# Two of twelve weight blocks of each half tile multiplied unsplit in fp32; projections issued in parts; the last tile's scaling and the final reads of the sums moved

## What was changed

In each half tile block 6 of `w_gate_up` and block 2 of `w_down` are no longer rounded and subtracted. TensorE multiplies them from the ring in plain fp32 with unsplit rows (`X32`, `A32`, which ScalarE copies from PSUM), into the upper 64 rows of the same sums; the slot is refilled when TensorE is done with it (`pe_chunk`). The neighbouring `hi` and `lo` count for two. In the attention a projection is issued in parts: its first two of eight steps ahead of the next unit's scores, more of it after them, and, where a unit has only one, the last three steps after `middle`. In the tail VectorE scales the last tile's result by weight and `gt2` in one instruction (ScalarE and GpSimd did it), SyncE reads `acc` into a buffer `AC3` with plain DMAs, and VectorE adds it; ScalarE does a square root ahead of time.

```diff
...
 HALVES = E // 2
+WHOLE_GU, WHOLE_DN = 6, 2
 MAX_TILES = 1 + HALVES + T * TOPK // (HALF + 1)
...
         AC2 = at("AC2", 96, [P, NT, D])
+        AC3 = at("AC3", 64, [P, NT, D])
         GF = at("GF", 112, [P, D])
...
         FOLD0 = at("FOLD0", 13, [P, P])
+        X32 = at("X32", 13.5, [P, HALF])
+        A32 = at("A32", 13.75, [P, 2, HALF])
...
                 load_gu(0, k % RING, k)
-            with sp.Fori(0, last_tile) as i:
+            def body(i, m):
                 e = sp.value_load(TILE_E[0:1, bass.ds(i, 1)], min_val=0, max_val=E - 1)
...
                 for k in range(CHUNKS):
...
-                    sp.wait_ge(lo_done, i * CHUNKS + (GU + k - RING + 1))
+                    if (is_half(m) and k == WHOLE_GU - GU + 2) or (is_half(m - 1) and k == WHOLE_DN + 2) \
+                            or (is_half(m + 1) and k == WHOLE_GU + RING):
+                        sp.wait_ge(pe_chunk, i * CHUNKS + (GU + k - RING + 1))
+                    else:
+                        sp.wait_ge(lo_done, i * CHUNKS + (GU + k - RING + 1))
                     if k < GU:
...
                         load_dn(e, (GU + k) % RING, k - GU)
...
+            for i in range(2):
+                body(i, i)
+            with sp.Fori(2, HALVES - 2) as i:
+                body(i, 2)
+            for i in range(HALVES - 2, HALVES + 2):
+                body(i, i)
+            with sp.Fori(HALVES + 2, last_tile) as i:
+                body(i, HALVES + 2)
             i = last_tile
...
             sp.dma_start(GF[:], rep(g_final, D)).then_inc(misc_in, 16)
+            sp.wait_ge(all_added, 1)
+            for t in range(NT):
+                sp.dma_start(AC3[:, t, :], acc[t * P:(t + 1) * P, :]).then_inc(rows_in[t], 16)
             for t in range(NT):
...
-            def project(job):
+            def project(job, first=0, last=8):
...
                 n = JOBS.index(job)
                 kind, what = job
-                if n >= 2:
+                if n >= 2 and first == 0:
                     before = JOBS[n - 2]
...
                 col %= PIECE
-                pe.wait_ge(win_in[WIN.index(w)], 16)
+                if first == 0:
+                    pe.wait_ge(win_in[WIN.index(w)], 16)
                 if kind == "qk":
-                    for k in range(C):
+                    for k in range(first, last):
                         mm = pe.matmul(PS[:, 6 + n % 2, :], w[:, k, col:col + P], HT[:, k, :],
...
                     _, width, _, t0, tiles = what
-                    for t in range(tiles):
-                        for k in range(C):
-                            mm = pe.matmul(PS[:, 6 + n % 2, t * width:(t + 1) * width],
-                                           HT[:, k, (t0 + t) * P:(t0 + t + 1) * P], w[:, k, col:col + width],
-                                           start=(k == 0), stop=(k == C - 1))
-                mm.then_inc(proj_done, 1)
+                    for m in range(first * tiles, last * tiles):
+                        t, k = m // C, m % C
+                        mm = pe.matmul(PS[:, 6 + n % 2, t * width:(t + 1) * width],
+                                       HT[:, k, (t0 + t) * P:(t0 + t + 1) * P], w[:, k, col:col + width],
+                                       start=(k == 0), stop=(k == C - 1))
+                if last == 8:
+                    mm.then_inc(proj_done, 1)
...
             for u in range(len(UNITS)):
+                jobs = UNIT_JOBS[u]
+                if jobs:
+                    project(jobs[0], 0, 2)
                 if u + 1 < len(UNITS):
                     scores(u + 1)
-                jobs = UNIT_JOBS[u]
                 if jobs:
-                    project(jobs[0])
+                    project(jobs[0], 2, 8 if len(jobs) > 1 else 5)
                 if u == 11:
...
                 middle(u)
-                if len(jobs) > 1:
-                    project(jobs[1])
+                if jobs:
+                    project(jobs[-1], 0 if len(jobs) > 1 else 5, 8)
                 if 11 <= u < 14:
...
+            def whole_gu(i, k):
+                s = GU + k
+                pe.wait_ge(ring_in[s % RING], i * 32 + 16 * (s // RING + 1))
+                for g in range(4):
+                    mm = pe.matmul(PS[0:HALF, 2 + g, :], X32[:], RINGB[:, s % RING, g * 512:(g + 1) * 512],
+                                   start=False, stop=False, skip_group_check=True)
+                mm.then_inc(pe_chunk, 1)
...
+            def whole_dn(i, q):
+                s = 2 * GU + q
+                pe.wait_ge(ring_in[s % RING], i * 32 + 16 * (s // RING + 1))
+                for r in range(2):
+                    for g in range(2):
+                        o = r * D + g * 512
+                        mm = pe.matmul(PS[0:HALF, 6 + g, :], A32[:, r, :], RINGB[:, s % RING, o:o + 512],
+                                       start=False, stop=False, skip_group_check=True)
+                mm.then_inc(pe_chunk, 1)
...
             def fold_y(tile):
...
                 for k in range(GU):
-                    (gu_chunk_half if next_half else gu_chunk)(i * CHUNKS + (GU + k), k)
+                    if next_half and k == WHOLE_GU:
+                        whole_gu(i, k)
+                    else:
+                        (gu_chunk_half if next_half else gu_chunk)(i * CHUNKS + (GU + k), k)
                     if k == 1 and before_half:
...
                 for q in range(DN):
-                    (dn_chunk_half if half else dn_chunk)(i * CHUNKS + (2 * GU + q), q)
+                    if half and q == WHOLE_DN:
+                        whole_dn(i, q)
+                    else:
+                        (dn_chunk_half if half else dn_chunk)(i * CHUNKS + (2 * GU + q), q)
                     if q == 0 and next_half:
...
-            def hi(i, k):
+            def hi(i, k, count=1):
...
                     act.wait_ge(pe_chunk, i * CHUNKS + (s - BUFS + 1))
-                act.activation(WH[:, b, :], RINGB[:, slot, :], ACT.Copy).then_inc(hi_done, 1)
+                act.activation(WH[:, b, :], RINGB[:, slot, :], ACT.Copy).then_inc(hi_done, count)
...
                 act.wait_ge(act_turned, n)
+                if rows == HALF:
+                    act.activation(A32[:], PSF[:, 0:D].rearrange("p (j m) -> p j m", j=C)[:, 2 * WHOLE_DN:2 * WHOLE_DN + 2, 0:HALF],
+                                   ACT.Copy, scale=1.0 / ALPHA)
                 act.activation(AH[:, :, 0:rows], PSF[:, 0:D].rearrange("p (j m) -> p j m", j=C)[:, :, 0:rows], ACT.Copy,
...
                 act.wait_ge(rows_turned, n)
+                if rows == HALF:
+                    act.activation(X32[:], PSF[:, WHOLE_GU * P:WHOLE_GU * P + HALF], ACT.Copy)
                 act.activation(dst[:, :, 0:rows], PSF[:, 0:D].rearrange("p (j m) -> p j m", j=C)[:, :, 0:rows], ACT.Copy
...
                 for k in range(4, 7):
-                    hi(i, k)
+                    if not (next_half and k == WHOLE_GU):
+                        hi(i, k, 2 if next_half and k == WHOLE_GU - 1 else 1)
                 if before_half:
...
                 for k in range(8, 11):
-                    hi(i, k)
+                    if not (half and k == GU + WHOLE_DN):
+                        hi(i, k, 2 if half and k == GU + WHOLE_DN - 1 else 1)
                 if next_half:
...
             act.activation(DWT[:], PS[0:E, 0, :], ACT.Copy).then_inc(dense_kept, 1)
-            act.wait_ge(pe_chunk, i * CHUNKS + CHUNKS)
-            act.wait_ge(y_free, i + 1)
-            act.wait_ge(weight_ready, i + 1)
-            act.activation(Y[:], PSF[:, 6 * 512:8 * 512], ACT.Copy, scale=WC[:, 0:1]).then_inc(y_kept, 1)
+            act.activation(rs, rs, ACT.Sqrt)
             for t in range(NT):
-                act.wait_ge(rows_in[t], 16)
+                act.wait_ge(base_ready, t + 1)
                 act.activation(FJ[:, t, :], AC2[:, t, :], ACT.Square,
...
                     add_rows(7)
-                for job in UNIT_JOBS[u][0:1]:
-                    keep(job)
+                if len(UNIT_JOBS[u]) > 1:
+                    keep(UNIT_JOBS[u][0])
                 if 3 <= u < 11:
                     add_chunk(12 + u - 3)
-                for job in UNIT_JOBS[u][1:]:
+                for job in UNIT_JOBS[u][-1:]:
                     keep(job)
...
-            def lo(i, k):
+            def lo(i, k, count=1):
...
                 v.tensor_tensor(WL[:, b, :], RINGB[:, slot, :], WH[:, b, :].bitcast(F32), ALU.subtract
-                                ).then_inc(lo_done, 1)
+                                ).then_inc(lo_done, count)
...
                 for k in range(4, 8):
-                    lo(i, k)
+                    if not (next_half and k == WHOLE_GU):
+                        lo(i, k, 2 if next_half and k == WHOLE_GU - 1 else 1)
                 (keep_turned_half if half else keep_turned)(i + 1)
                 for k in range(8, 11):
-                    lo(i, k)
+                    if not (half and k == GU + WHOLE_DN):
```

(39 more changed lines are left out.)

## The program it belongs to

```python
def moe_ffn(h, w_router, b_router, w_gate_up, b_gate_up, w_down, b_down):
    ...                                  # T = 512 tokens, D = D_FF = 1024
    logits = jnp.dot(hf, w_router, preferred_element_type=jnp.float32) + b_router.astype(jnp.float32)
    top_logit, top_e = lax.top_k(logits, TOP_K)                  # 4 of 32 experts
    weights = jax.nn.softmax(top_logit, axis=-1).astype(h.dtype)
    ...                                  # assignments sorted by expert, in blocks of one expert
    def expert_block(args):
        xb, e = args
        gu = xb @ w_gate_up[e] + b_gate_up[e]                    # [1024, 2048]
        gate = jnp.minimum(gu[:, :D_FF], SWIGLU_LIMIT)
        up = jnp.clip(gu[:, D_FF:], -SWIGLU_LIMIT, SWIGLU_LIMIT)
        act = (up + 1.0) * gate * jax.nn.sigmoid(SWIGLU_ALPHA * gate)
        return act @ w_down[e] + b_down[e]                       # [1024, 1024]
    ...
    out = jnp.zeros((n_tok, D), h.dtype).at[row_tok].add(ys * row_w[:, None])

def reference(x, c, ...):
    c_act = jax.nn.silu(c)
    for l in range(DEPTH):               # DEPTH = 1
        mod = (c_act @ w_mod[l] + b_mod[l])[:, None, :]
        sh1, sc1, gt1, sh2, sc2, gt2 = jnp.split(mod, 6, axis=-1)
        h = rms_norm(x, g_norm_mix[l]) * (1.0 + sc1) + sh1
        x = x + gt1 * token_mixer(h, w_in[l], w_out[l], g_group[l], swa_sinks[l], rel_bias)
        h = rms_norm(x, g_norm_ffn[l]) * (1.0 + sc2) + sh2
        x = x + gt2 * moe_ffn(h, w_router[l], b_router[l], w_gate_up[l], b_gate_up[l],
                              w_down[l], b_down[l])
    return rms_norm(x, g_final)
```

## Baseline

| what | value |
|---|---|
| time, median of 3 runs | 1628.98 us (1626.0 to 1630.77) |
| the profiled execution: time | 1632.13 us |
| its span in the profile | 1630.4 us |
| its mean granted clock of TensorE | 0.927 of full |
| TensorE busy (matmul) | 1420.0 us, 87% |
| VectorE busy | 1367.1 us, 84% |
| ScalarE busy | 1023.1 us, 63% |
| GpSimd busy | 675.6 us, 41% |
| read from HBM, whole span | 478.02 MB |

### Its profile

One profiled execution on the slowest core, in us unless ns is written; L12 is line 12 of the kernel. 1 busy time (PEld: TensorE's weight loads), 2 busy tenths in 40 slices (PEclk: granted clock), 3 DMA queues, 4 the chain that ended last, 5 costly groups with the idle time before them and its releaser, 6 DMA issues.

```text
span 1630.4 us, 18303 instructions
## 1 busy us (share of the span) xinstructions
PE 1420.0 (87%) x5904; PEld 1070.7 (66%) x5904; DVE 1367.1 (84%) x1001; ACT 1023.1 (63%) x818; POOL 675.6 (41%) x314
## 2 busy tenths in 40 slices
PE   3998887897698788888888878999999999999984
PEld 2654554445576666666666656788888888888862
DVE  5434356765789999999999999999999999999983
ACT  2142322402287888888788887777777777777761
POOL 1010000000224656677567665564454544455541
PEclk8899999997698889998899989999999999999996
DMA  9902113044489999999999999999999999999965
GB/s 382 360 9 78 51 52 133 13 155 181 145 335 349 379 380 376 375 381 382 387 379 375 386 390 381 361 358 387 396 384 390 377 374 370 385 381 382 375 231 136
DMA packets 106685, 493.20 MB, mean 303 GB/s; under 512 B 11852, under 2 KB 21944, under 8 KB 72796
## 3 DMA queue, kind: packets, MB, share of 16 engines
q1 hardware_dynamic: 97352, 466.18, 73.7%
q0 software_dynamic: 8976, 26.22, 6.7%
q10 hardware_dynamic: 324, 0.36, 0.1%
HBM read 478.02 MB, written 20.22 MB: 306 GB/s over the span
## 4 chain that ended last, share of the span: by engine, by line
PE 49%; DVE 29%; issue 11%; DMA 5%; ACT 3%; SPq 2%; POOL 1%; DVEq 0%; POOLq 0%; ACTq 0%
PE PS L728 21%; DVE WL L1463 21%; PE PS L770 9%; PE PS L523 4%; PE PS L680 3%; PE PS L618 2%; PE PS L529 1%; DMA MBC<-in_w_mod 1%; PE PS L576 1%; DMA RINGB<-in_w_gate_up 1%; PE PS L588 1%; DVE UC L1472 1%; PE PS L719 1%; PE PS L777 1%; DVE GC L1471 1%
## 5 line engine op out<-in xcount | busy, mean ns | idle before, releaser
L1463 DVE TENSOR_TENSOR WL<-RINGB,WH 128x2048 fp32r<-128x2048 f32 x396 | 993.3, 2556 | 38.0 <-ACT WH L1001 37.0
L1001 ACT ACTIVATE WH<-RINGB 128x2048 fp32r<-128x2048 f32 x396 | 752.1, 1914 | 222.1 <-PE PS L728 105.0
L738 PE MATMUL PS<-WH,XH 128*128 128x512 f32 x512 | 228.0, 445 | 79.4 <-DVE WL L1463 76.3
L738 PE MATMUL PS<-WL,XH 128*128 128x512 f32 x512 | 222.3, 434 | 0.0
L728 PE MATMUL PS<-WH,XH 128*128 128x512 f32 x512 | 201.6, 394 | 6.4 <-DVE WL L1463 6.4
L728 PE MATMUL PS<-WH,XL 128*128 128x512 f32 x512 | 200.0, 391 | 0.0
L728 PE MATMUL PS<-WL,XH 128*128 128x512 f32 x512 | 199.8, 390 | 0.0
L1651 POOL TENSOR_TENSOR Y<-Y,GT 128x1024 f32<-128x1024 f32 (+1 forms) x33 | 123.7, 3750 | 159.1 <-ACT Y L1042 99.5
L738 PEld LDWEIGHTS PS<-WH,XH 128*128 128x128 f32 x512 | 107.6, 210 | 122.6 <-DVE WL L1463 90.0
L1670 POOL TENSOR_TENSOR UC<-UC,SG 128x1024 f32<-128x1024 f32 (+1 forms) x33 | 135.1, 4093 | 78.4 <-ACT SG L1012 34.0
L1640 POOL CAST TOKC<-TOKF 128x1 int32 (+1 forms) x34 | 36.8, 1083 | 250.2 <-PE PS L719 250.2
(11 more groups left out here) (306 smaller groups left out, 2004.2 us busy)
## 6 DMA issues: line engine op xcount, KB each, us to landing
RINGB<-in_w_gate_up SPq DMA_DIRECT2D x264, 1024.0 KB, 8.6
RINGB<-in_w_down SPq DMA_DIRECT2D x132, 1024.0 KB, 7.4
WIN<-in_w_in SPq DMA_DIRECT2D x3, 3072.0 KB, 24.4
MBC<-in_w_mod SPq DMA_DIRECT2D x4, 2048.0 KB, 19.9
MBR<-in_w_mod SPq DMA_DIRECT2D x8, 1024.0 KB, 17.3
MB<-in_w_mod SPq DMA_DIRECT2D x8, 1024.0 KB, 5.3
WOUT<-in_w_out SPq DMA_DIRECT2D x1, 4096.0 KB, 12.7
acc<-ZERO POOLq DMA_DIRECT2D x1, 2560.0 KB, 18.7
```

What stands on the lines that cost most here:

```text
L738: mm = pe.matmul(PS[:, 2 + g, :], XH[:, k, :], ws[:, b, g * 512:(g + 1) * 512], start=(k == 0 and n == 0), stop=False, skip_group_check=True)
L1001: act.activation(WH[:, b, :], RINGB[:, slot, :], ACT.Copy).then_inc(hi_done, 1)
L1463: v.tensor_tensor(WL[:, b, :], RINGB[:, slot, :], WH[:, b, :].bitcast(F32), ALU.subtract).then_inc(lo_done, 1)
```

## Expected

VectorE was taken to set the pace in the sixteen half tiles. Half tiles 37 us, tail 5 and projections 3 gave 1629 - 45 = 1584 us, put at 1586 for coupling of ring, clock and engines; range 1568 to 1609.

## Timing with the edit

The kernel now needs 1.0% less time.

The changed kernel takes 1612.57 us (median of 4 runs, 1609.58 to 1614.69) against 1629.88 us for the kernel before beside it. The ratio is 0.9895 with a 95% interval of 0.9867 to 0.9922: 17 us faster, where 44 were forecast. Some executions of a kernel run some per cent slower at a lower granted clock; all medians and ratios here are of the others.

A forecast was written before the change was run, and what follows sets the result against it.

The forecast's parts named there:

- the attention: Attention before the tiles: parts of projections fill short gaps of TensorE, 3 us gained, marked uncertain.
- TensorE's wait was taken to vanish: Half tiles: TensorE's tile without its wait 29.3 us, with whole blocks 32.5 or about 30; 32.2 taken, 37 us gained.
- The prices: Half tiles: two subtractions fewer save VectorE 5.3 us; two whole blocks at 3.4 us instead of 1.8 add 3.2 to TensorE.
- late slots: Half tiles: late slots starve the ring, TensorE stays at low clock; half tile 36 us, kernel 1645 us; chance of slower 0.04.
- the DMA's floor: Half tiles: from 379 GB/s there and 418 early in the kernel, the DMA needs at least about 31.3 us each.
- VectorE did set the pace before: Half tiles before the change: VectorE sets the pace, busy 479.22 of 480 us, about 34.5 us a half tile.
- The fp32 products: Whole blocks on TensorE: a plain fp32 product of 512 columns costs 0.86 us, a whole block 3.4 us.
- The tail: End of kernel: GpSimd's gating (2.36 us) goes, accumulating reads become plain, VectorE's additions partly refill the time; 5 us gained.

## Review

### Why the prediction was wrong: the half tiles gave nothing and the attention gave 15 us

The kernel became 17 us faster (1629.88 to 1612.57 us, ratio 0.9895). The forecast was 44 us, to 1586 us with a range from 1568 to 1609: the direction was right, the size was not, and neither was the place.

**The main cause of the measured gain is the attention.** The first tile of the experts starts at 411.3 us instead of 426.3, 15.0 us earlier, and in the code ahead of it only the projections in parts and the order of VectorE's copies were changed. With the two blocks split, rounded and subtracted again, and only the attention and the tail changed, the ratio was 0.987 (0.983 to 0.991): the whole gain. The forecast gave the attention 3 us, for parts of projections that fill short gaps of TensorE. The reason was right and the term was mis-sized: no sum of the gaps stood behind it. In the trace of before TensorE idled 32.7 of the 232 us from 100 to 332 us, in many waits of at most 2.5 us, most of them for copies of VectorE and ScalarE; after the change the same work (199 us) has 17.9 us of idle time in it. In one unit near 250 us the copy stood in VectorE's queue behind the copy of the whole projection and eight other pieces; that unit took 15.0 us, and takes 12.0 now. The two edits of the attention (parts on TensorE, order on VectorE) were not run apart.

**The step that failed: TensorE's wait was taken to vanish.** The forecast took two subtractions off VectorE (5.3 us of 34.5), added 3.2 us for the two unsplit, or whole, blocks to the 29.3 us of TensorE's work, and let the half tile go to 32.2 us, 37 us in all. The half tile stayed at 34.3 us. The stretch from 560 to 1040 us ends 44 us past the start of the first full tile before the change, and 58 us past it after. So these are the windows of fourteen half tiles alone, from the start of tile 3 to that of tile 17, before and after (us, busy us of TensorE's matmuls, its weight loads, VectorE, ScalarE and GpSimd, granted clock, DMA share, GB/s), and what TensorE and VectorE waited for after:

```profile
515.32:996.11 480.79, 402.00 (x1654) 311.76 (x1653) 478.23 (x225) 400.06 (x254) 312.54 (x112) 0.90 1.00 382
...
501.81:981.95 480.14, 434.76 (x1654) 281.98 (x1652) 408.60 (x196) 353.22 (x252) 263.19 (x112) 0.96 0.99 380
```

```profile
PE PS L763 <- DVE WL L1516: 42.6, 40, 2.3
PE PS L828 <- POOL UC L1730: 2.3, 1, 2.3
...
DVE WL L1516 <- ACT WH L1050: 71.9, 33, 6.1
```

The prices were near: TensorE's recorded busy time rose from 402.00/14 = 28.7 to 434.76/14 = 31.1 us a tile, at a granted clock of 0.96 instead of 0.90, and a whole block takes 3.65 us where 3.4 were forecast. But TensorE's idle time, 5.6 us a tile before, was still 3.2 us, nearly all of it waits for subtractions, and 31.1 and 3.2 are the old 34.3 us again. VectorE's freed time (two subtractions, 5.3 us) turned into idle time: 71.9/14 = 5.1 us a tile.

Where that idle time stands is seen in one tile, in the timelines of ScalarE, VectorE and TensorE, with what ended the idle time in brackets. First two rows of the kernel before, then the kernel after:

```profile
648.50 5.50 ACT L1001 ACTIVATE WH<-RINGB 128x2048 fp32r<-128x2048 f32 x3
654.03 1.88 ACT L1032 ACTIVATE BR<-PS 64x2048 fp32r<-64x2048 f32 x1
```

```profile
671.25 1.88 ACT L1086 ACTIVATE BR<-PS 64x2048 fp32r<-64x2048 f32 x1 [2.92 <-PE PS L763]
673.16 1.92 ACT L1050 ACTIVATE WH<-RINGB 128x2048 fp32r<-128x2048 f32 x1
...
675.10 2.29 DVE L1516 TENSOR_TENSOR WL<-RINGB,WH 128x2048 fp32r<-128x2048 f32 x1 [3.57 <-ACT WH L1050]
...
676.57 3.65 PE L793 MATMUL PS<-RINGB,A 128*64 128x512 f32 x8
...
691.33 0.50 PE L763 MATMUL PS<-WH,XH 128*128 128x512 f32 x1 [2.21 <-DVE WL L1516]
...
699.51 3.65 PE L783 MATMUL PS<-RINGB,X 128*64 128x512 f32 x8
```

A split block costs TensorE 1.8 us and VectorE 2.6, so over the split blocks TensorE comes to wait for VectorE (2.21 us at 691.33). A whole block costs TensorE 3.65 us and VectorE nothing. Most of VectorE's idle time is one gap of 3.5 to 6.1 us in each tile, where the `w_gate_up` blocks end. There ScalarE waits until TensorE has multiplied the last of them, which the whole block 6 delays (2.92 us of waiting at 671.25). In fourteen tiles it waits 48.2 us there, where it waited 5.4 us before the change and 12.1 us with the products of the whole blocks left out. It then copies the lower rows of the sums (`BR`, 1.88 us) and only then rounds the next block (1.92 us) for VectorE, which has stood for 3.57 us by then. By the code both the copy and that rounding need the same product of TensorE, the rounding because there are four buffers. Before the change ScalarE rounded one more block just ahead of this copy, and so VectorE had work meanwhile; that block is block 2 of `w_down`, one of the two that were taken away.

So the two engines are slow in turn, and too little rounded work lies between them to carry one over the other's slow phase. That both sides are needed the runs show: without the products of the whole blocks the half tile took 32.3 us, and with the products in place and each subtraction on half its columns 31.7 us. What would close the gap is not shown: no run had more buffers, another order on ScalarE, or other blocks left whole.

**The DMA was the wrong worry, and so were late slots.** The forecast set the DMA's floor at 31.3 us and took the slower slots for the main risk. With an eighth of the whole blocks loaded a half tile still took 34.0 us, and with the products kept but the slots refilled as soon as the block had landed 34.2. With the halved subtractions the DMA carried 411 GB/s at 31.7 us, close to that floor, and ScalarE waited for loads in 81 of 400 us, so the DMA is likely the next limit; no run tested it. A DMA share of 1.00 at 379 to 382 GB/s had not meant a full DMA. After the two traces alone the theory was that the DMA limits; it was these runs that overturned it.

**VectorE did set the pace before, as forecast.** It was busy 479.22 of 480 us before the change. With the blocks split again it is busy 400.00 of 400 us, and with their loads cut as well 34.0 us a tile remain, two disturbed tiles left aside. The change removed that limit and put a second one at the same 34.3 us in its place.

**The fp32 products.** The forecast's 0.86 us for a product of 512 columns came from the projections; here it is 0.91 (3.65/4), against 0.23 us from one split product to the next. The Trainium skill, FP8 and Floating Point Precision, section TensorE Precision Notes, says that true fp32 makes four passes through the array. The trace agrees, at about four times.

**The tail** gave 3.0 us where 5 were forecast. The scaling on GpSimd is gone and the plain reads do not show on the chain any more. In the chain of waits after the change the bias products and VectorE's own work carry the end:

```profile
1581.85 9.82 PE PS L899 x16
...
1591.76 1.24 DVE AC L1603
...
1593.02 1.24 DVE AC L1604
...
1594.28 1.24 DVE AC L1617
```

### What to carry to other kernels

When work moves from a busy engine to another, do not compare their sums over a tile alone: lay the blocks in order and ask how far the buffers between the two engines let one run ahead, because an engine that is slower in some blocks and faster in the others hands its waits back. Two limits at the same value (here VectorE's 34.3 us, then TensorE's 31.1 with 3.2 of idle time) make a relief of one worth nothing, and halving one engine's work in an otherwise unchanged kernel tells quickly who still holds whom. In a loop of in-order engines, look at what stands in the queue ahead of the instruction that another engine waits for, and add up the short gaps before putting a price on filling them: here other work put into them, together with a new order of VectorE's copies, brought 15 us of 32.7.

### What the runs showed of the hardware that was not expected

A one-column copy on GpSimd took 2.24 us in nearly every tile, about as long as one of VectorE's subtractions, and 16.1 us twice in the kernel with split blocks and an eighth of two blocks loaded, both times in a tile of 47 us. The second of them, from GpSimd's timeline, and the same copy with the subtractions halved:

```profile
684.41 16.09 POOL L1725 COPY WC<-SLOTW 128x1 f32 x1
...
620.78 0.17 POOL L1716 COPY WC<-SLOTW 128x1 f32 x1
```

Behind the first of the long copies TensorE stood 14.8 us for GpSimd's next product. With the subtractions halved the gating on GpSimd took 2538 ns in the mean instead of 4251, and GpSimd was busy 115.74 us in 400 instead of 208.07. VectorE pays too: in the changed kernel two subtractions in a row took 4.48 us (at 667.06 us), and a single one beside GpSimd's scaling and copy 3.40 us (at 696.79 us). The Trainium skill, SBUF — State Buffer, section Who interferes with whom, says that a VectorE instruction with two inputs in SBUF contends with a GpSimd instruction that reads SBUF. These rows agree with it, and no run here took the contention alone away.

The DMA's share stood at 1.00 to 1.02 for 379 GB/s (before the change), 402 (without the products of the whole blocks) and 411 (with halved subtractions) alike, so in this kernel the share did not tell how much more the DMA could carry.
